# A hybrid diffusion layer on eight cores: the gate third of the modulation made earlier, the last token blocks reordered, and the split of the first modulation changed

## The diff under test

1. GpSimd asks for the last third of the modulation's weights (two loads of 1 MB) before it normalises the residual tile and tile pairs 7 and 8, not after.
2. TensorE multiplies that third in four parts, one behind each of the four feature groups of `project(4)`, into a PSUM bank outside the ring; VectorE adds the bias soon after. Before, it stood behind the tables.
3. The gates and keys of block 3 are split: three tiles of each come right behind `project(4)`, ahead of the convolution of block 4; the fourth tile goes with block 4's gates, and its keys behind those.
4. The extra products on the identity in the first modulation are 11 and 8, not 8 and 6.
5. Of the eight chunks that modulate blocks 0 and 1, VectorE takes six and ScalarE two, where each took four.

```diff
@@ -175,14 +175,12 @@
     groups += [("x", j, f) for j, f in FIRST_X]
     groups += [("c", 0, f) for f in range(4)] + [("v", 0, f) for f in range(2)] + [("c", 1, f) for f in range(4)]
     groups += [("g", 0, 0), ("k", 0, 0), ("k", 0, 1)] + [("v", 1, f) for f in range(4)]
-    for j in range(2, 5):
+    for j in range(2, 4):
         groups += [("x", j, f) for f in range(4)] + [("c", j, f) for f in range(4)] + [("v", j, f) for f in range(4)]
-        if j == 4:
-            groups += [("c", 5, 0), ("g", 3, 0), ("g", 4, 0)]
-        else:
-            groups.append(("g", j - 1, 0))
-        groups += [("k", j - 1, f) for f in range(4)]
-    groups += [("gate", 0, 0)] + [("k", 4, f) for f in range(4)]
+        groups += [("g", j - 1, 0)] + [("k", j - 1, f) for f in range(4)]
+    groups += [("x", 4, f) for f in range(4)] + [("g", 3, 0)] + [("k", 3, f) for f in range(3)]
+    groups += [("c", 4, f) for f in range(4)] + [("v", 4, f) for f in range(4)]
+    groups += [("c", 5, 0), ("g", 4, 0), ("k", 3, 3)] + [("k", 4, f) for f in range(4)]
     gno = {k: g for g, k in enumerate(groups)}
     free_at = []
...
@@ -217,6 +215,11 @@
             return T_ALL - 1, 1
         t0, N = BLOCKS[j]
         return (t0, N - 1) if j == 1 else (t0 - 1, N)
+
+    def gate_tiles(j):
+
+        t0, N = BLOCKS[j]
+        return t0 // 128 - (1 if j == 4 else 0), (t0 + N) // 128 - (1 if j == 3 else 0)
 
     def conv_end(j):
 
...
@@ -327,6 +330,10 @@
                 e.wait_ge(p_in, n + 4)
                 eng.tensor_tensor(out=x_of(j), in0=x_of(j), in1=bin_, op=ALU.add).then_inc(p_pre, 1)
 
+            e.wait_ge(t_ring, gno["ada", 0, 0] + 1)
+            for i in range(2):
+                eng.dma_start(out=wadag[i], in_=wada_v[:, 4 * i:4 * i + 4, 2048:3072]).then_inc(d_wada[4 + i], 16)
+
             j = RESIDUALS[0]
             e.wait_ge(p_xn, 4)
             eng.tensor_scalar(out=x_of(j), in0=x_of(j), scalar1=nm[:, j + 2:j + 3], scalar2=stats[:, j + 2, 1:2],
@@ -336,9 +343,6 @@
             normalise(7)
             normalise(8)
             e.wait_ge(p_xn, 8)
-            e.wait_ge(t_ring, gno["ada", 0, 0] + 1)
-            for i in range(2):
-                eng.dma_start(out=wadag[i], in_=wada_v[:, 4 * i:4 * i + 4, 2048:3072]).then_inc(d_wada[4 + i], 16)
             plus_shift(0)
             for n in range(1, 4):
                 e.wait_ge(v_pre, n)
...
@@ -374,23 +378,38 @@
                     if c % 4 == 3:
                         m.then_inc(t_tr, 1)
 
+            def gate_third(n):
+                if n == 0:
+                    for i in range(2):
+                        e.wait_ge(d_wada[4 + i], 16)
+                    e.wait_ge(a_mod, 24)
+                    e.wait_ge(v_uT, 32)
+                for n in range(2 * n, 2 * n + 2):
+                    for k in range(8):
+                        m = eng.matmul(bank_of[7][:, 2 * n:2 * n + 2], lhsT=wadag[k // 4][:, k % 4, n * 128:(n + 1) * 128], rhs=scc[:, k, :],
+                                       start=(k == 0), stop=(k == 7))
+                if n == 7:
+                    m.then_inc(t_gate, 1)
+
             def project(j, fs=range(4)):
                 t0, N, c0 = xcols(j)
                 for f in fs:
...
+                            e.wait_ge(a_mod, 4 + 4 * (2 * j - 3) + k + 1)
                         elif f == 0:
-                            e.wait_ge(v_uT, 8 + 4 * (2 * j - 3) + k - 4 + 1)
+                            e.wait_ge(v_uT, 12 + 4 * (2 * j - 3) + k - 4 + 1)
                         m = eng.matmul(bk[:, 0:N], lhsT=wxm[:, k, f * 128:(f + 1) * 128], rhs=uT[:, k, t0:t0 + N],
                                        start=(k == 0), stop=(k == 7))
                     m.then_inc(t_ring, 1)
+                    if j == 4:
+                        gate_third(f)
 
             def conv(j):
                 t0, N = conv_cols(j)
@@ -417,23 +436,23 @@
                 m.then_inc(t_ring, 1)
 
             def gates(j):
-                t0, N, c0 = xcols(j)
+                tt0, tt1 = gate_tiles(j)
                 bk = bank("g", j, 0)
-                e.wait_ge(a_ring, free_at[conv_end(j)][1])
+                e.wait_ge(a_ring, free_at[conv_end(j) if j != 3 else gno["c", 3, 3]][1])
                 e.wait_ge(v_ring, 4)
-                for tt in range(N // 128):
+                for tt in range(tt0, tt1):
                     for c in range(8):
-                        src = xcT[:, c, t0 + tt * 128:t0 + tt * 128 + 128] if c < 4 else \
-                            xmT[:, c - 4, c0 + tt * 128:c0 + tt * 128 + 128]
-                        m = eng.matmul(bk[:, tt * 16:tt * 16 + 16], lhsT=src, rhs=wgc[:, c, :], start=(c == 0), stop=(c == 7))
+                        src = xcT[:, c, tt * 128:tt * 128 + 128] if c < 4 else \
+                            xmT[:, c - 4, xcol(tt * 128):xcol(tt * 128) + 128]
+                        m = eng.matmul(bk[:, (tt - tt0) * 16:(tt - tt0) * 16 + 16], lhsT=src, rhs=wgc[:, c, :], start=(c == 0), stop=(c == 7))
                 m.then_inc(t_ring, 1)
 
-            def tokens(kind, j):
+            def tokens(kind, j, tiles=None):
 
                 t0, N, c0 = xcols(j)
                 if kind == "k":
-                    e.wait_ge(a_ring, free_at[conv_end(j)][1])
-                for tt in range(ntile(j)):
+                    e.wait_ge(a_ring, free_at[conv_end(j) if tiles != range(3) else gno["c", 3, 3]][1])
+                for tt in tiles or range(ntile(j)):
                     bk = bank(kind, j, tt)
                     for h in range(4):
                         if kind == "v":
...
@@ -485,7 +504,7 @@
                     m.then_inc(t_ring, 1)
                 if c >= 2:
                     e.wait_ge(a_uT, 2)
-                    for _ in range(8 if c == 2 else 6):
+                    for _ in range(11 if c == 2 else 8):
                         eng.matmul(bank_of[6], lhsT=ident_b[:], rhs=xcT[:, 0, 0:512], start=True, stop=True)
             for h in range(2):
                 for j in range(2):
@@ -498,29 +517,23 @@
             tokens("k", 0)
             transposes(4)
             tokens("v", 1)
-            for j in range(2, 5):
+            for j in range(2, 4):
                 project(j)
-                if j < 4:
-                    transposes(2 * j + 1)
+                transposes(2 * j + 1)
                 conv(j)
                 tokens("v", j)
-                if j < 4:
-                    transposes(2 * j + 2)
-                else:
-                    conv_last()
+                transposes(2 * j + 2)
                 gates(j - 1)
-                if j == 4:
-                    gates(4)
                 tokens("k", j - 1)
+            project(4)
+            gates(3)
+            tokens("k", 3, range(3))
+            conv(4)
+            tokens("v", 4)
+            conv_last()
+            gates(4)
+            tokens("k", 3, range(3, 4))
             tables()
-            bk = bank("gate", 0, 0)
-            for i in range(2):
-                e.wait_ge(d_wada[4 + i], 16)
-            for n in range(8):
-                for k in range(8):
-                    m = eng.matmul(bk[:, 2 * n:2 * n + 2], lhsT=wadag[k // 4][:, k % 4, n * 128:(n + 1) * 128], rhs=scc[:, k, :],
-                                   start=(k == 0), stop=(k == 7))
-            m.then_inc(t_ring, 1)
             tokens("k", 4)
 
         @block.scalar
...
@@ -592,7 +605,7 @@
                 t0, N = BLOCKS[j]
                 e.wait_ge(v_AB, 3)
                 e.wait_ge(a_uT, halves(j)[-1] + 1)
-                for c in range(1, 8, 2):
+                for c in (3, 7):
                     eng.activation(out=uT[:, c, t0:t0 + N], in_=uT[:, c, t0:t0 + N], func=AF.Identity,
                                    scale=AB[:, jj, 0, c:c + 1], bias=AB[:, jj, 1, c:c + 1]).then_inc(a_mod, 1)
             for f in (0, 2):
@@ -605,29 +618,30 @@
             k_tokens(0)
             gather_modulated(4)
             v_tokens(1)
-            for j in range(2, 5):
+            for j in range(2, 4):
                 x_features(j)
-                if j < 4:
-                    gather_modulated(2 * j + 1)
+                gather_modulated(2 * j + 1)
                 c_features(j)
                 v_tokens(j)
-                if j < 4:
-                    gather_modulated(2 * j + 2)
-                else:
-                    t0, N = conv_cols(5)
-                    g = gno["c", 5, 0]
-                    e.wait_ge(t_ring, g + 1)
-                    for f in range(4):
-                        m = eng.activation(out=xcT[:, f, t0:t0 + 1], in_=RING[g % 4][:, f:f + 1], func=AF.Silu,
-                                           bias=vecs[:, V_CB + f:V_CB + f + 1])
-                    m.then_inc(a_ring, 1)
-                    e.wait_ge(a_scc, 1)
-                    eng.activation(out=cc[:], in_=cc[:], func=AF.Ln, scale=0.0, bias=1.0).then_inc(a_scc, 1)
-                    e.wait_ge(v_ring, free_at[gno["g", 4, 0]][1])
```

(112 more changed lines are left out.)

## The program it belongs to

```python
# per core: x (2048, 1024), ctx (256, 1024); 2304 tokens in all, width 1024
h  = layer_norm(x) * ln_in_g + ln_in_b
hc = layer_norm(ctx) * ln_in_g + ln_in_b
shift, scale, gate = split(silu(c) @ w_ada + b_ada, 3)      # the modulation, three thirds of 1024
u  = h * (1 + scale) + shift                                # the same for ctx, with c_ctx
q_a, kv_a, k_r, z_a, x_m, o_m, z_m = split(u @ w_in, ...)   # x_m: 512 wide
xc = silu(dwconv(x_m, 3 taps) + conv_b)
q, k, v = headwise(xc, w_mq), headwise(xc, w_mk), headwise(x_m, w_mv)
g  = concat([q, k, v]) @ w_gate + b_gate                    # 16 gates to a token
li, lf = g[0], log_sigmoid(g[1])                            # and g[2], g[3] backward
...                                                         # mLSTM both ways, latent attention
y = mixer_output(...)
return layer_norm(ALPHA * h + gate * y) * ln_g + ln_b       # gate is first used here
```

## Baseline

| what | value |
|---|---|
| time, median of 3 runs (range) | 599.88 us (599.77 to 600.3) |
| the profiled execution: its own time; its span (core 1, the slowest) | 599.8 us; 597.3 us |
| spans of cores 0 to 7 | 596.1, 597.3, 596.4, 595.2, 594.6, 596.7, 595.0, 594.2 us |
| core 1, busy share of the span: PE, ACT, DVE, POOL | 90%, 75%, 72%, 49% |
| core 1, last project of the front (block 4) | starts at 101.08 us, 7.07 us |
| core 1, last convolution column (`conv_last`) ends; its eviction by ScalarE ends | 112.61 us; 113.43 us |
| core 1, gates of blocks 3 and 4 end on PE | 114.42 us |
| core 1, key evictions of block 4 end; first matmul of the next stage | 121.81 us; 122.29 us |
| core 1, TensorE's granted clock in 120 to 124 us | 0.50 |

### Its profile

One profiled execution on the slowest core, in us unless ns is written; L12 is line 12 of the kernel. 1 busy time (PEld: TensorE's weight loads), 2 busy tenths in 40 slices (PEclk: granted clock), 3 DMA queues, 4 the chain that ended last, 5 costly groups with the idle time before them and its releaser, 6 DMA issues.

```text
span 597.3 us, 16457 instructions; the slowest of 8 cores (594.2 to 597.3 us)
## 1 busy us (share of the span) xinstructions
PE 535.5 (90%) x5531; PEld 317.4 (53%) x5531; DVE 431.7 (72%) x1152; ACT 448.7 (75%) x669; POOL 293.5 (49%) x305
## 2 busy tenths in 40 slices
PE   0279899888889999999899999999999999999995
PEld 0255555654545556555466655655555555555552
DVE  2645977448887647778687756777877887787786
ACT  2044666547667556666599999999999999999973
POOL 5000188846565232222014558766667666666716
PEclk9997999979999999999999999999999999999998
DMA  8998773960008130000247622211352222122115
GB/s 183 206 163 232 212 134 46 234 111 2 1 2 164 27 71 3 0 2 1 44 104 176 112 90 62 65 38 45 99 143 73 72 64 80 39 71 73 37 37 176
DMA packets 30208, 52.17 MB, mean 87 GB/s; under 512 B 2696, under 2 KB 21136, under 8 KB 29360
## 3 DMA queue, kind: packets, MB, share of 16 engines
q1 hardware_dynamic: 23712, 36.80, 20.8%
q0 software_dynamic: 6416, 14.34, 15.6%
HBM read 51.29 MB, written 10.49 MB: 103 GB/s over the span
## 4 chain that ended last, share of the span: by engine, by line
PE 37%; ACT 11%; issue 2%; DVE 1%; DVEq 0%; ACTq 0%
PE pair L1800 15%; ACT PT L1872 10%; PE pair L1824 9%; PE pair L1816 9%; PE pair L1777 2%; PE pair L1760 1%; PE pair L1756 0%; PE pair L1852 0%; DVE Qh L1925 0%; ACTq L36 0%; DVEq L1565 0%; ACT L1866 0%; DVE st6o L1986 0%; DVE uT L1992 0%; DVE mvt L1988 0%
## 5 line engine op out<-in xcount | busy, mean ns | idle before, releaser
L1872 ACT ACTIVATE PT<-pair 128x1024 bf16<-128x1024 f32 x245 | 237.0, 1039 | 4.1 <-PE pair L1800 3.0
L1800 PE MATMUL pair<-Qh,Kn 128*128 128x512 bf16 x432 | 128.3, 378 | 2.6 <-ACT PT L1872 1.1
L1816 PEld LDWEIGHTS pair<-VA,PT 128*128 128x128 bf16 x1960 | 87.2, 97 | 45.0 <-issue 0.7
L1816 PE MATMUL pair<-VA,PT 128*128 128x65 bf16 x1960 | 95.3, 193 | 0.0
L978 POOL TENSOR_TENSOR Vw<-Vtm,tabs 128x516 bf16<-128x516 bf16 x36 | 38.9, 1082 | 77.6 <-PE pair L1128 70.8
L1824 PE MATMUL pair<-wout,ycatT 128*128 128x512 bf16 x256 | 71.0, 379 | 0.0
L1872 ACT ACTIVATE wkv<-pair 128x1024 bf16<-128x1024 f32 x43 | 44.9, 1044 | 0.9 <-PE pair L1800 0.4
L1280 DVE SCALAR_TENSOR_TENSOR Cst<-Cst,tabs,pair 128x129 f32<-128x129 f32 x136 | 38.1, 343 | 9.0 <-PE pair L1118 8.8
L1800 PE MATMUL pair<-Qh,Kh 128*128 128x512 bf16 x144 | 42.6, 378 | 2.2 <-PEq L953 1.2
L1800 PEld LDWEIGHTS pair<-Qh,Kn 128*128 128x128 bf16 x432 | 32.5, 97 | 21.9 <-issue 5.6
L1194 ACT ACTIVATE Cs<-Cst,tabs 128x129 bf16<-128x129 f32 x128 | 41.0, 395 | 4.0 <-DVE Cst L1280 3.9
(11 more groups left out here) (286 smaller groups left out, 1154.2 us busy)
## 6 DMA issues: line engine op xcount, KB each, us to landing
ycatT<-w_ada POOLq DMA_DIRECT2D x6, 1024.0 KB, 23.0
extra<-x SPq DMA_DIRECT2D x6, 512.0 KB, 9.3
Kh<-x SPq DMA_DIRECT2D x6, 512.0 KB, 10.2
out<-uT SPq DMA_DIRECT2D x12, 256.0 KB, 2.5
uT<-x SPq DMA_DIRECT2D x10, 256.0 KB, 3.9
out<-xcT SPq DMA_DIRECT2D x10, 256.0 KB, 2.5
qnT<-x SPq DMA_DIRECT2D x4, 512.0 KB, 4.7
WBb<-w_in POOLq DMA_DIRECT2D x2, 1024.0 KB, 10.2
```

The source lines that it names most:

```text
L1800: m = eng.matmul(SC[pair_no(g)][:, 512 * k:512 * k + 512], lhsT=KA[hp][a][:, kt * 128:kt * 128 + 128], rhs=Qh[a], start=True, stop=True)
L1816: m = eng.matmul(ACC[:, t, 0:65], lhsT=PT[slot_no(g)][:, k, 128 * t:128 * t + 128], rhs=VA[:, kt, 2 * hp + a, 0:65], start=(kt == 0 and t ...
L1872: eng.activation(out=PT[slot_no(g)].rearrange("p k t -> p (k t)"), in_=SC[pair_no(g)][:], func=AF.Exp, scale=ATT_SCALE).then_inc(a_exp, 1)
```

## A guess before measuring

TensorE, busy nearly throughout, was taken to bound the front up to the meeting of all engines. Core 1: -2.5 + 0.7 + 1.7, about 0; cores 0 and 2: +1.6; slowest core 0.5 us later: 600.4 us, range 598.0 to 602.4.

## Measured

The edit hardly moved the run time (+0.42%).

The changed kernel takes 601.91 us (median of 10 runs) against 599.78 us for the kernel before in the same rounds (10 runs): the ratio is 1.0042, with a 95% interval of 1.003 to 1.0055, so about 2.5 us slower. The forecast was 600.4 us. Disturbed runs, in which one die ran slower than the other, are left out of every ratio.

What follows compares the result with a forecast made beforehand.

Steps and rivals of the forecast that it cites:

- The start: First projection: extra products keep TensorE's clock up; core 1 gains about 2.5 us, cores 0, 2 and 7 at most 0.8.
- The end: Front's closing chain: `conv_last` about 3.35 us later, key evictions end about 123.6 against 121.81 us, a loss of 1.7 us.
- The GpSimd term: Middle of the front: GpSimd issues two loads (1.60 us) ahead of two normalisations TensorE awaits; 0.7 us of loss.
- The way to the other side: Front's end: clock stays up, returning 2 us and more next stage, GpSimd's delay hidden: 597.6 us; over 0.2% faster 0.25.

Runs made afterwards that it cites:

- The early issue alone: The kernel before with only the two loads of the gate third asked for earlier on GpSimd: 599.77 us against 599.7 us, ratio 1.0001 (0.9987 to 1.0014).

## Afterwards

### Why the prediction was right in its range and wrong in its likeliest outcome

The time, 601.91 us, lies inside the range of 598.0 to 602.4 us around the forecast of 600.4 us. The likeliest outcome, within 0.2% of before, did not come: the kernel is 0.42% slower (ratio 1.0042, interval 1.003 to 1.0055), which had a chance of 0.35.

**The main cause of the outcome.** Splitting block 3's gates and keys costs most. It puts three tiles of each ahead of the last convolution, so the closing chain (last convolution column, block 4's gates, tables, exponentials, key evictions) starts 1.3 us later. The chain gets no shorter for it: behind the last column TensorE waits for what those tiles used to cover, 0.96 us for the column's eviction on the changed kernel's slowest core against 0.15 us before. With only the split taken back, the stretch from block 4's projection to the next stage fell from 22.81 to 20.57 us and the ratio from 1.0042 to 1.0015. With only the split put into the kernel before, the same stretch grew from 20.85 to 22.39 us, at a ratio of 1.0011 (0.9999 to 1.0024). The second cause is that GpSimd issues two loads for 1.57 us ahead of a normalisation that TensorE waits for: 1.2 us of wait on every core. With both taken back the ratio is 1.0003.

**The start.** The prediction gave core 1 a gain of 2.5 us from a clock that stays up, and the three cores that already had the full clock at most 0.8 us. From the first projection to block 2's, core 1 went from 23.44 to 21.06 us (2.4 us), those three by 1.3, 0.75 and 0.8 us, and the median core from 22.52 to 21.34 us. The number came, but in part by luck: in two other kernels with the old start the median core took 21.56 and 21.62 us, so most of that gain was the difference between two executions. In 46 to 48 us the granted clock was below full speed on 3 of 40 cores with the new start and on 8 of 24 with the old one, so an effect is likely, but smaller than these numbers, and not proven. With only the new start put into the kernel before, the time was 0.9993 of before (0.9978 to 1.0007).

Two statements failed. The extra products were said to fit into waits on loads. Where they ran at the lower clock, at 0.43 us each, the first projection began up to 1.0 us after its weights were there (up to 0.6 us before the change). Its median start moved from 45.88 to 46.61 us, though the landing of the loads moves it by more between runs. And everything behind the front was taken as fixed. In the five kernels with the new start, the work from early in the next stage to the last product took 450.18 to 450.44 us, in the three with the old one 449.53 to 449.78 us.

By the Trainium skill (TensorE: Matmul & The Clock Gate, section "What's actually happening") the number of products at the lower clock differs from run to run of one kernel. The traces agree: with the old start, five of eight cores were at 0.50 in 46 to 48 us in one execution, one in another and none in a third, for the same work.

**GpSimd.** The mechanism was forecast, a normalisation delayed by the issue of loads. Its term, 0.7 us, was an assumption, and it measured 1.56 us (from block 3's projection to block 4's, 15.61 to 17.17 us). GpSimd was busy nearly without a gap before that normalisation, and its result had little slack: 1.35 of the 1.57 us reached the transposes that await it. A further 0.22 us came ahead of block 4's projection, from a cause that was not isolated. With the same loads issued 20 us sooner, in idle time, the stretch was back at 15.60 us, though the stretch from the first projection to block 2's then took 21.93 us instead of 21.34 us.

**The end.** The term was +1.7 us, and the stretch from block 4's projection to the next stage measured +1.96 us. The chain was the one forecast. `conv_last` was to be 3.35 us later and was 2.87 us later (11.52 to 14.39 us after the projection's start): the gate third cost 1.6 us there (13.12 us without the split) and the split 1.27 us. From the end of `conv_last` to the end of the tables it is 0.2 us longer, and behind the tables 1.1 us came back, where the gate third had stood.

**The sum.** The forecast was 0.5 us above before; the ratio says 2.5 us. Only the start had been counted as paying for the rest. It was to return 0.8 to 2.5 us and returned 0.5 us net in the two profiled executions (-1.2 and +0.7). The GpSimd term was 0.9 us too small and the end's 0.3 us. The rest of the span, which the prediction took as fixed, was 0.8 us longer (474.68 to 475.49 us). Of that, 0.15 us stand in the next stage's first 18 us, where the clock rose later (at 3.6 to 4.8 us into the stage instead of 2.6 to 3.7 us); the other 0.66 us are those that go with the new start.

**The way to the other side.** It needed the higher clock to hold over the end of the front. The windows show the opposite: 0.77 in 116 to 120 us and 0.50 in 120 to 128 us on the slowest core.

**What stays open.** The stretches of the traces add up to more than the times: 3.6 us of median span against 2.5 us by the ratio. In part this is because the time is that of the slowest core, and in the kernel before the cores differ more: its slowest core was on average 2.7 us above the mean of the eight on one chip and 2.0 us on another, the changed kernel's 1.7 us. With the split alone the mean span is 1.8 us above before's and the time 0.7 us. The early issue alone lengthened its stretch by 1.3 us and left the time at 1.0001 and the mean span at 0.1 us above before. What paid for it isn't known, so how the 2.5 us divide between the two causes is known only as far as each was taken back from the changed kernel (0.27% for the split, 0.10% for the issue). Why the later stages are slower with the new start is open too.

### What to carry to other kernels

Small independent work behind the last large block is what fills the waits of a closing chain. Before it is moved ahead to make the end shorter, look at what stands on each wait of that chain, since the same work put in front of it delays the chain by most of its length and leaves the waits bare. An issue of a load is work of the engine that issues it: put it where that engine is idle, not in front of a result that another engine is waiting for, and look at what the other engines do meanwhile. A gain read from one execution against another is first compared with a third that has the old code.

### What the runs showed that was not expected

- Issuing two loads of 1 MB took GpSimd 1.57 to 1.64 us, and where it had little slack nearly all of it reached TensorE (15.61 to 17.17 us in that stretch). Issued in GpSimd's idle time instead, the loads cost nothing in that stretch (15.60 us), but a normalisation that VectorE did meanwhile took 1.92 us instead of 1.54 us on all 16 cores of two kernels, and the stretch from the first projection to block 2's took 21.93 and 22.09 us against 21.34 to 21.66 us.
- Five kernels with the new start took some 0.6 us more than three with the old one over later stages that the start's edit doesn't touch (450.2 to 450.4 against 449.5 to 449.8 us).
- The clock in the front's end differs between executions of kernels that have the same end: from block 4's projection to the next stage the median core took 20.85 us in the kernel before and 19.91 us in the kernel with only the start changed, and the cores of the latter 18.95 to 21.60 us. A change of 1 us there can't be judged by one profile; where every core moved by the same amount, as in the stretch of the GpSimd wait, it can.
- Products that are meant to keep the clock up take nearly twice as long on a core that is at the lower level: eight took 1.89 us on core 6 and 3.41 us on core 7 of the changed kernel.
